# A new order of the work ahead of x1, in a decoder layer with sparse attention, gated DeltaNet and expert retrieval

## The chip, the cores and the metric

The kernel runs on all 8 cores of one Trainium2 chip. Each core computes 32 of the 256 tokens, and nothing is exchanged between cores. The metric is the device time of the slowest core. Three runs of the kernel before took 267.86, 269.22 and 271.33 us, so the median is 269.22 us.

## The reference, cut to what matters

One layer, width 1024, 256 tokens, float32:

```python
h = rmsnorm(x); proj = h @ w_in
o_a = nsa(...)        # 8 heads of 64, 2 groups: compressed (32 positions), selected and window branch
o_b = gdn(...)        # 4 heads of 128: conv of 4 taps + silu on q, k, v; chunks of 64
x = x + concat(o_a, o_b) @ w_out          # this sum is "x1"
x = x + peer(rmsnorm(x))                  # 8 heads, top 16 of 128 x 128 keys; rows of two 16384 x 1024 tables
# in gdn: m = I + strict lower (k*beta) @ k.T * decay;  u, w = solve(m, ...)
# in peer: act = gelu(x . u_tab[e]); out = sum(gate * act * v_tab[e])
```

With 256 tokens all key blocks are selected, so the selected and the window branch are both plain causal attention. A core needs keys, values and the DeltaNet state of all earlier tokens, so it computes k and v for all 256 positions itself.

## The kernel before, in words

**One table of jobs.** `job_list()` (L147) returns a list of jobs. Every engine walks through this list in its order (L533 on GpSimd, the loops over `JOBS` and `TAKEN` on the others) and does its own part of each job. TensorE (PE) writes job n into PSUM bank n modulo 8 and signals `ps_full`; VectorE (DVE) or ScalarE (ACT) reads the bank and signals `ps_free`. A job may start on PE when the job 8 places ahead of it has left its bank. As each engine keeps the list's order, a part that waits holds up all later parts on its engine.

**The jobs.** `ssq`, `rcol`: the norm. `kv1`: keys and values of the compressed branch and the DeltaNet gates. `k` (L607, 2 jobs of 16 matmuls of 256 columns) and `v` (one such job) with `v1` (L599, 2 jobs of 8 matmuls): DeltaNet's keys and values for all 256 positions, transposed; each is followed on DVE by a conv of 4 taps (L1082, L1084) and on ACT by a silu (L917, L978). `kx`, `kvv` (L615, 8 matmuls per half of the positions): keys and values of the other two branches; DVE rotates the keys (`rotate_keys`). `own` (L621): the core's 32 tokens, queries, gates and z; DVE norms and rotates the query (L1358 to L1096). `gq`, `gqt`: the DeltaNet query, with a conv of its own. `kk` (L654): the products k k', from which DVE builds the matrices that are to be inverted (L1268 to L1292). `windows()` (L1187) and `h1` (L775), `h1t`, `c2k`, `c2v`: the compressing network.

**The inverse.** The 8 matrices of 128 x 128 (2 chunks, 4 heads) are inverted by levels. `w32` and `p32`, levels 1 to 4, work on the 32 x 32 blocks of the diagonal: `w32` (L681) multiplies the block of A by the present inverse, 32 matmuls of 32 x 32; DVE masks the result (L1301); `p32` (L688) multiplies by the inverse again; DVE subtracts (L1296) and transposes (L1298). `w5`, `p5` and `w6`, `p6` (L713, L720) join blocks to 64 and to 128. Then the chain `r1`, `x`, `r0`, `og` (L729, L737 to L741, L746, L753) applies the inverse to the core's queries and ends in the output of DeltaNet, which DVE norms and gates (L1339 to L1347). `s`, `pt`, `o`, `sc`, `pct`, `oc` are the scores, transposed weights and outputs of attention. `ot` and `y` (L836) project 4 of 8 pieces each to x1: `y` 0 is the attention half, `y` 1 the DeltaNet half.

**After x1.** `q` (L854) and the lines to L873 find the 128 experts per token, GpSimd (POOL) gathers 32 tiles of 512 KB from each of two tables (L543), DVE takes the dot products (L1513) and PE sums the second table's rows (L899).

**Weights.** One buffer W of 26880 columns holds all weights by turns; SyncE (SP) issues all loads in one order (L402 to L434), and a load into a place in use waits for the `ps_full` of its last reader. The expert rows go into the same buffer.

## Time and profile before

| | |
|---|---|
| median of 3 runs | 269.22 us (267.86 to 271.33) |
| the profiled execution's own time | 268.55 us |
| its span on the slowest core (0) | 266.7 us (other cores 259.1 to 265.7) |
| PE busy | 187.6 us, 70%; 1857 passes and as many weight loads |
| DVE busy | 128.1 us, 48% |
| ACT, POOL busy | 43.1 us, 76.9 us |
| DMA | 67.51 MB, mean 253 GB/s |
| granted PE clock, mean per core | 0.717 to 0.763 |

The profile is of core 0, the slowest. Times are microseconds from the start of its span. A row of the timeline merges instructions of one line; what stands in brackets is how long the engine idled ahead of it, and what ended that. An fp32 matmul of the program shows as two passes, so x64 stands for 32 matmuls. "issue" is idle time for which the profile shows no releaser.

### The profile page before, as it was taken

The numbers are of one execution on the slowest core, as the hardware profiler recorded it, in microseconds if no ns is written. First come the engines' busy times: TensorE is split into PE (matmuls) and PEld (weight loads), VectorE is DVE, ScalarE is ACT, GpSimd is POOL, SyncE is SP. The second block draws the span as 40 slices with busy tenths as digits, with TensorE's granted clock in tenths as the row PEclk, the third lists the DMA queues.
The fourth block names the chain that finished last, engine by engine and source line by source line (L and its number), as shares of the span: only waits on it lengthen the run. The fifth ranks groups of instructions, "written<-read, shape, count | busy, mean of one in ns | idle before, by whom it ended". The sixth has DMA issues, their size and how long they took to land.

```text
span 266.7 us, 4607 instructions; the slowest of 8 cores (259.1 to 266.7 us)
## 1 busy us (share of the span) xinstructions
PE 187.6 (70%) x1857; PEld 120.1 (45%) x1857; DVE 128.1 (48%) x409; ACT 43.1 (16%) x100; POOL 76.9 (29%) x93
## 2 busy tenths in 40 slices
PE   8899999996966994899897100000598649965863
PEld 8689989873734682798464100000111001222520
DVE  1403867965590745623218783100499679900000
ACT  3435152230010076310012100200000000000000
POOL 3000002210100022000007077775177747745000
PEclk9999999999895997555699855555555555579979
DMA  7999999978594089980000169999999999999971
GB/s 191 333 349 343 328 354 323 334 251 315 167 305 167 2 267 318 332 349 2 0 2 9 25 197 274 324 336 345 317 336 318 332 338 314 340 323 329 315 271 51
DMA packets 13124, 67.51 MB, mean 253 GB/s; under 512 B 1584, under 2 KB 2608, under 8 KB 11440
## 3 DMA queue, kind: packets, MB, share of 16 engines
q0 software_dynamic: 9216, 33.56, 38.4%
q1 hardware_dynamic: 3888, 33.67, 38.0%
q8 instruction: 14, 0.23, 0.3%
q14 instruction: 6, 0.05, 0.1%
HBM read 66.90 MB, written 0.13 MB: 251 GB/s over the span
## 4 chain that ended last, share of the span: by engine, by line
PE 40%; POOL 13%; issue 12%; DVE 11%; another core or an unknown queue 10%; DMA 10%; ACT 3%; POOLq 0%; SPq 0%; DVEq 0%
POOL W L543 13%; PE PS L615 8%; PE PS L607 8%; DMA W<-in_v,E 7%; PE PS L599 3%; DMA E<-in_xt 2%; PE PS L836 2%; PE PS L621 2%; DVE E L1119 2%; PE PS L564 2%; DVE E L1084 1%; PE PS L854 1%; PE PS L628 1%; PE PS L820 1%
## 5 line engine op out<-in xcount | busy, mean ns | idle before, releaser
L890 PE MATMUL PS<-E 96*128 96x512 bf16 x64 | 32.5, 621 | 27.3 <-DVE E L1475 19.0
L1513 DVE SCALAR_TENSOR_TENSOR E<-W,PS 128x1024 f32<-128x1024 f32 x32 | 37.0, 1215 | 5.6 <-issue 4.3
L543 POOL DMA_INDIRECT W<-in_u,E x32 | 30.2, 945 | 22.5 <-issue 8.9
L543 POOL DMA_INDIRECT W<-in_v,E x32 | 30.0, 936 | 15.5 <-issue 12.4
L899 PE MATMUL PS<-W,E 128*32 128x256 f32 x256 | 23.4, 451 | 10.2 <-issue 5.1
L890 PEld LDWEIGHTS PS<-E 96*128 96x128 bf16 x64 | 4.6, 113 | 54.4 <-issue 42.5
L460 POOL TENSOR_TENSOR E<-E,MHALF 128x1 f32<-128x1 f32 (+4 forms) x8 | 6.6, 826 | 56.6 <-DVE E L1343 22.1
L615 PE MATMUL PS<-W,E 128*128 128x256 f32 (+1 forms) x96 | 22.1, 385 | 0.0
L607 PE MATMUL PS<-E,W 128*128 128x256 f32 x96 | 21.2, 379 | 0.0
L899 PEld LDWEIGHTS PS<-W,E 128*32 128x32 f32 x256 | 10.3, 124 | 23.7 <-issue 23.0
L615 PEld LDWEIGHTS PS<-W,E 128*128 128x128 f32 x96 | 17.9, 190 | 2.8 <-DMA W<-in_kv 0.3
L607 PEld LDWEIGHTS PS<-E,W 128*128 128x128 f32 x96 | 18.1, 190 | 2.4
L873 PE MATMUL PS<-C,E 128*32 128x16 f32 x64 | 1.7, 218 | 21.2 <-DVE E L1152 12.5
L1519 DVE TENSOR_TENSOR E<-X,PS 128x256 f32<-128x256 f32 x1 | 0.4, 421 | 30.6 <-PE PS L899 30.6
L479 POOL TENSOR_TENSOR E<-E,PR 128x256 f32<-128x256 f32 x2 | 1.4, 724 | 45.8 <-DVE E L1351 45.8
L1084 DVE SCALAR_TENSOR_TENSOR E<-E,PR 128x256 f32<-128x256 f32 (+1 forms) x36 | 13.1, 405 | 0.6
L1007 ACT ACTIVATE E<-PS 128x256 f32<-128x256 f32 (+5 forms) x23 | 8.4, 393 | 28.8 <-PE PS L564 20.0
L873 PEld LDWEIGHTS PS<-C,E 128*32 128x32 f32 x64 | 1.3, 148 | 21.6 <-issue 21.6
L1060 ACT ACTIVATE E<-E 128x8 f32<-128x8 f32 x4 | 0.8, 209 | 61.8 <-DVE E L1513 43.4
L1475 DVE COPY E<-PS 128x16 f32<-128x16 f32 x2 | 0.3, 175 | 19.9 <-remote 19.3
L564 PE MATMUL PS<-C,E 128*128 128x128 f32 (+2 forms) x39 | 7.8, 320 | 2.6 <-DVE E L1387 1.7
L599 PE MATMUL PS<-E,W 128*128 128x256 f32 x32 | 9.4, 458 | 0.0
(261 smaller groups left out, 280.1 us busy)
## 6 DMA issues: line engine op xcount, KB each, us to landing
W<-in_wq SPq DMA_DIRECT2D x2, 4096.0 KB, 22.6
W<-in_own SPq DMA_DIRECT2D x1, 4192.0 KB, 39.2
W<-in_gk SPq DMA_DIRECT2D x4, 1024.0 KB, 16.9
W<-in_w SPq DMA_DIRECT2D x2, 2048.0 KB, 16.3
W<-in_wout SPq DMA_DIRECT2D x1, 4096.0 KB, 18.0
W<-in_kv SPq DMA_DIRECT2D x1, 2048.0 KB, 23.8
W<-in_gq SPq DMA_DIRECT2D x1, 2048.0 KB, 44.6
W<-in_kv SPq DMA_DIRECT2D x1, 1056.0 KB, 8.6
```

The lines of the kernel that those rows point to most:

```text
L460: g.tensor_tensor(a, a, half, ALU.pow).then_inc(signal, 1)
L543: g.indirect_dma_start(ring(n), None, dram["u" if n < OWN else "v"], bass.IndirectOffsetOnAxis(EROW[:, t:t + 1], 0)).then_inc(row_in[n % R ...
L564: last = nc.tensor.transpose(b[0:n, at:at + parts], a, IDENT[0:parts, 0:parts])
L599: last = mm(b[:, 0:S], GK[3][:, c, T * P:(T + 1) * P], HT[:, c], start=c == 0, stop=c == DC - 1)
L607: last = mm(b[:, i * S:(i + 1) * S], GK[n][:, c, i * P:(i + 1) * P], HT[:, c], start=c == 0, stop=c == DC - 1)
L615: last = mm(b[:, 0:hi - lo], HT[:, c, T * P:(T + 1) * P], KVW[n][:, c, lo:hi], start=c == 0, stop=c == DC - 1)
L621: last = mm(b[rows(j), 0:OWNW], HT[:, c, OWN0:S], OWNWT[:, c, j], start=c == 0, stop=c == DC - 1)
L890: last = mm(PS[:, k + i, :], SELX[0:PARTS * OWN, n % PAIRS], HB[0:PARTS * OWN, i * 512:(i + 1) * 512], start=True, stop=True)
L899: last = mm(PS[rows(j), 2 * BSLOTS, 0:YW], COEFZ[:, t], ring(n)[:, j * YW:(j + 1) * YW], start=t == 0, stop=t == OWN - 1)
L1007: release(A(dst, src, ACT.Copy), *job)
L1084: ins = v.scalar_tensor_tensor(out[:, i], src[:, i, j:j + n], w[:, k, j:j + 1], out[:, i], ALU.mult, ALU.add)
L1513: v.scalar_tensor_tensor(JUNK[t % 2], ring(t), 1.0, PS[:, k:k + 2, :].rearrange("p k n -> p (k n)"), ALU.mult, ALU.mult, accum_out=DOTS[:, ...
```

## The change

The table in `job_list()` gets another order, and the loads of SP follow it. `v` is now four jobs of 8 matmuls, one per head, of which two stand between levels 1 and 2 and one each behind `p5` and `p6`; `kvv` moves back, `gq` forward. `vtok` transposes two heads for both halves, in place of four heads for one half. `w32` takes two 64 x 64 blocks of A (with zeros beside the 32 x 32 blocks, set once by POOL) in place of four of 32 x 32: 16 matmuls in place of 32. `windows()` runs on DVE behind `w32` 3 in place of `p32` 2. The second half of the query weights is loaded in four parts, behind `h1`, `v` 1, `v` 3 and `kvv` 1. The buffers are laid out anew.

```diff
@@ -146,26 +146,26 @@

...
-    jobs = [("ssq",), ("kv1", 0), ("rcol",), ("kv1", 1), ("k", 0), ("gcol",), ("gb", 0), ("gb", 1), ("k", 1), ("kx", 0), ("kvv", 0),
-            ("kk", 0), ("kk", 1), ("v", 0), ("kvct", 0), ("kvct", 1), ("kx", 1)]
+    jobs = [("ssq",), ("kv1", 0), ("rcol",), ("kv1", 1), ("k", 0), ("gcol",), ("gb", 0), ("gb", 1), ("k", 1), ("kx", 0),
+            ("kvct", 0), ("kvct", 1), ("kk", 0), ("kk", 1), ("kx", 1), ("gq",)]

     for step, fill in (
-            ([("w32", 1)], [("kvv", 1)]),
-            ([("p32", 1)], [("own",)]),
-            ([("w32", 2)], [("v1", 0)]),
-            ([("p32", 2)], [("gq",)]),
-            ([("w32", 3)], [("v1", 1)]),
-            ([("p32", 3)], [("qt",), ("gqt", 0), ("gqt", 1), ("h1",)]),
-            ([("w32", 4)], [("kt", 0), ("kt", 1), ("vtok", 0), ("vtok", 1)]),
-            ([("p32", 4)], [("h1t",), ("kc",), ("kq",), ("lq",)]),
-            ([("w5",)], [("s", 0), ("s", 1), ("c2k",), ("c2v",)]),
-            ([("p5",)], [("s", 2), ("s", 3), ("kct",)]),
-            ([("w6",)], [("pt", 0), ("pt", 1), ("sc",)]),
-            ([("p6",)], [("pt", 2), ("pt", 3)]),
-            ([("r1",)], [("o", 0), ("o", 1)]),
-            ([("x",)], [("o", 2), ("o", 3), ("pct",)]),
-            ([("r0",)], [("oc",)]),
-            ([("og",)], [("ot", 0), ("y", 0)])):
+            ([("w32", 1)], [("own",)]),
+            ([("p32", 1)], [("gqt", 0), ("gqt", 1), ("v", 0)]),
+            ([("w32", 2)], [("v", 1)]),
+            ([("p32", 2)], [("kt", 0), ("kt", 1), ("qt",), ("kq",), ("lq",)]),
+            ([("w32", 3)], [("kvv", 0)]),
+            ([("p32", 3)], [("h1",)]),
+            ([("w32", 4)], [("h1t",), ("s", 0), ("s", 1)]),
+            ([("p32", 4)], [("kvv", 1)]),
+            ([("w5",)], [("c2k",), ("c2v",), ("kc",), ("vtok", 0)]),
+            ([("p5",)], [("v", 2)]),
+            ([("w6",)], [("kct",), ("s", 2), ("s", 3)]),
+            ([("p6",)], [("v", 3)]),
+            ([("r1",)], [("sc",), ("pt", 0), ("pt", 1), ("o", 0)]),
+            ([("x",)], [("vtok", 1), ("pt", 2), ("pt", 3), ("o", 1)]),
+            ([("r0",)], [("pct",), ("o", 2), ("o", 3)]),
+            ([("og",)], [("oc",), ("ot", 0), ("y", 0)])):
         jobs += step + fill
...
-A0, B0 = 0, DC * 2 * GW
+Q0 = DC * 512
+B0 = Q0 + DC * GW
 C0 = B0 + DC * JJ * OWNW
-G0 = C0 + DC * 512
-E0 = G0 + DC * GW
 KV1W = 4 * DH + 2 * GH
-W_COLS = E0 + DC * KV1W
+K0 = C0 + DC * KV1W
+V0 = K0 + DC * 256
+W_COLS = V0 + DC * 768
 RING = W_COLS // D
...
         ITB = take(2 * NT * GH * BLK, QP_AT).rearrange("p (k n c) -> p k n c", k=2, c=BLK)
-        ACB, WB = (take(NT * GH * BLK, QP_AT + (2 + i) * NT * GH * BLK).rearrange("p (n c) -> p n c", c=BLK) for i in range(2))
+        WB = take(NT * GH * BLK, QP_AT + 2 * NT * GH * BLK).rearrange("p (n c) -> p n c", c=BLK)
...
         W5 = take(NT * GH * BLK, SQX_AT).rearrange("p (n c) -> p n c", c=BLK)
         W6 = take(NT * GH * HALF, SQX_AT + NT * GH * BLK).rearrange("p (n c) -> p n c", c=HALF)
+        ACB = take(NT * GH * HALF, SQX_AT + NT * GH * (BLK + HALF)).rearrange("p (n c) -> p n c", c=HALF)
         KX = take(GW, DL_AT).rearrange("p (h n) -> p h n", h=GH)
         RT1, NR1, D0, RT0 = (take(GH * OWN, DL_AT + GW + i * GH * OWN).rearrange("p (h t) -> p h t", h=GH) for i in range(4))
-        SM = [take(S, CV_AT + 4 * S + u * S) for u in range(4)]
+        SM = [take(S, NT * 4 * 2 * DH + u * S) for u in range(4)]
...
@@ -289,9 +295,9 @@
...
-        SQQ = take(GH * OWN, QP_AT + 4 * QPW).rearrange("p (h t) -> p h t", h=GH)
...
-        GQT, HS = (take(256, TMP2_AT + i * 256) for i in range(2))
+        GQT, HS = take(256), take(256, TMP2_AT)
...
-            sp.dma_start(flat(KVW[1]), dram["kv1"]).then_inc(kv_in[1], 16)
+            sp.dma_start(flat(KVW["kv1"]), dram["kv1"]).then_inc(kv_in["kv1"], 16)
             sp.dma_start(C[:, 0:NFIRST], dram["consts"][:, 0:NFIRST]).then_inc(load_in["first"], 16)
+            sp.dma_start(flat(GK[0]), dram["gk"][0]).then_inc(gk_in[0], 16)
             sp.dma_start(PR, dram["params"]).then_inc(load_in["params"], 16)
-            for i in range(3):
-                sp.dma_start(flat(GK[i]), dram["gk"][i]).then_inc(gk_in[i], 16)
-            sp.dma_start(flat(KVW[0]), dram["kv0"]).then_inc(kv_in[0], 16)
+            sp.dma_start(flat(GK[1]), dram["gk"][1]).then_inc(gk_in[1], 16)
+            sp.dma_start(flat(KVW["kx"]), dram["kx"]).then_inc(kv_in["kx"], 16)
             sp.dma_start(C[:, NFIRST:], dram["consts"][:, NFIRST:]).then_inc(load_in["consts"], 16)
-            sp.dma_start(flat(GK[3]), dram["gk"][3]).then_inc(gk_in[3], 16)
+            sp.dma_start(flat(GQW), dram["gq"]).then_inc(load_in["gq"], 16)
             sp.dma_start(L, dram["local"]).then_inc(load_in["local"], 16)
             sp.dma_start(OWNWT.rearrange("p c j n -> p (c j n)"), dram["own"]).then_inc(load_in["own"], 16)
-            sp.dma_start(flat(GQW), dram["gq"]).then_inc(load_in["gq"], 16)
+            sp.dma_start(flat(GK[2]), dram["gk"][2]).then_inc(gk_in[2], 16)
+            sp.dma_start(flat(KVW["kvv"]), dram["kvv"]).then_inc(kv_in["kvv"], 16)
+            sp.dma_start(flat(GK[3]), dram["gk"][3]).then_inc(gk_in[3], 16)

             full(sp, "k", 1)
             sp.dma_start(flat(W1[0]), dram["w1"][0]).then_inc(w1_in[0], 16)
             sp.dma_start(X, dram["x"]).then_inc(load_in["x"], 16)
             sp.dma_start(FG, dram["fg"]).then_inc(load_in["fg"], 16)
             sp.dma_start(flat(SUBK), dram["subk"]).then_inc(load_in["subk"], 16)
-            full(sp, "kvv", 1)
+            full(sp, "kx", 1)
             sp.dma_start(flat(W1[1]), dram["w1"][1]).then_inc(w1_in[1], 16)
-
             full(sp, "own")
             sp.dma_start(flat(WOUT), dram["wout"]).then_inc(load_in["wout"], 16)

             full(sp, "h1")
-            sp.dma_start(flat(WQ[1]), dram["wq"][1]).then_inc(wq_in[1], 16)
-            full(sp, "v1", 1)
             sp.dma_start(flat(WQ[0]), dram["wq"][0]).then_inc(wq_in[0], 16)
+            for n, reader in enumerate((("h1",), ("v", 1), ("v", 3), ("kvv", 1))):
+                full(sp, *reader)
+                at = slice(n * 2 * D, (n + 1) * 2 * D)
+                sp.dma_start(flat(WQ[1])[:, at], dram["wq"][1][:, at]).then_inc(wq_in[1], 16)
...
                 g.memset(m, 0.0).then_inc(s["inv_zero"], 1)
+            full(pool, "ssq")
+            g.memset(ACB, 0.0).then_inc(s["acb_zero"], 1)
...
-                elif kind == "v1":
-                    pe.wait_ge(gk_in[3], 16)
+                elif kind == "v":
+                    pe.wait_ge(gk_in[2 + T // 2], 16)
                     for c in range(DC):
-                        last = mm(b[:, 0:S], GK[3][:, c, T * P:(T + 1) * P], HT[:, c], start=c == 0, stop=c == DC - 1)
-                    end(last)
-                elif kind in ("k", "v"):
-                    n = a[0] + (2 if kind == "v" else 0)
-                    pe.wait_ge(gk_in[n], 16)
+                        last = mm(b[:, 0:S], GK[2 + T // 2][:, c, T % 2 * P:(T % 2 + 1) * P], HT[:, c], start=c == 0, stop=c == DC - 1)
+                    end(last)
...
                 elif kind == "vtok":
-                    pe.wait_ge(s["silu_ready"], 5)
-                    transposes(b, [CV[:, 4 + h, T * P:(T + 1) * P] for h in range(GH)])
...
                     for n in range(NT * GH):
-                        for r in map(rows, range(NBLK)):
+                        for r in (slice(0, HALF), slice(HALF, P)):
                             last = mm(b[r, n * BLK:(n + 1) * BLK], ACB[r, n], ITB[r, 1, n], start=True, stop=True)
...
-                    for i in (1, 0):
-                        pe.wait_ge(wq_in[i], 16)
+                    pe.wait_ge(wq_in[0], 16)
+                    pe.wait_ge(wq_in[1], 64)
...
                     evacuated(act, *job)
+                    act.wait_ge(s["acb_zero"], 1)
                     for k in range(NBLK):
                         r = slice(k * BLK, (k + 1) * BLK)
-                        A(ACB[r, T * GH:(T + 1) * GH], AM[r, T, :, r], ACT.Copy).then_inc(s["acb_ready"], 1)
+                        A(ACB[r, T * GH:(T + 1) * GH, k % 2 * BLK:(k % 2 + 1) * BLK], AM[r, T, :, r], ACT.Copy).then_inc(s["acb_ready"], 1)
...
-                elif kind == "v1":
-                    act.wait_ge(s["conv_ready"], 4 + T)
-                    A(CV[:, 6 + T], CV[:, 6 + T], ACT.Silu).then_inc(s["silu_ready"], 1)
-                elif kind in ("k", "v"):
-                    if job != ("k", 0):
-                        silu(a[0] + (2 if kind == "v" else 0))
+                elif kind == "v":
+                    act.wait_ge(s["conv_ready"], 3 + T)
+                    A(CV[:, 4 + T], CV[:, 4 + T], ACT.Silu).then_inc(s["silu_ready"], 1)
+                elif kind == "k" and T == 1:
+                    silu(1)
...
-                    if kind == "gq":
+                    if kind == "h1":
...
-                    for h in range(GH):
-                        ins = A(VB[:, T, h], b[:, h * P:(h + 1) * P], ACT.Copy, scale=vscale[:, T, h:h + 1])
+                    for n in range(4):
+                        h, t = 2 * T + n // 2, n % 2
+                        ins = A(VB[:, t, h], b[:, n * P:(n + 1) * P], ACT.Copy, scale=vscale[:, t, h:h + 1])
                     release(ins, *job)
```

**PE, from the first to the last product of level 2 and on.** L681 in the kernel before (L691 after) is `w32`, L688 (L698) `p32`. Before:

```order
L681 MATMUL PS<-E 32x32 x32
L615 MATMUL PS<-W,E 128x256 x8
L688 MATMUL PS<-E 32x32 x32
L621 MATMUL PS<-W,E 32x262 x32
L681 MATMUL PS<-E 32x32 x32
L599 MATMUL PS<-E,W 128x256 x8
L688 MATMUL PS<-E 32x32 x32
L628 MATMUL PS<-W,E 35x256 x16
L681 MATMUL PS<-E 32x32 x32
```

After:

```order
L691 MATMUL PS<-E 64x32 x16
L631 MATMUL PS<-W,E 32x262 x32
L698 MATMUL PS<-E 32x32 x32
L645 MATMUL PS<-C,E 128x35 x4
L611 MATMUL PS<-E,W 128x256 x8
L691 MATMUL PS<-E 64x32 x16
L611 MATMUL PS<-E,W 128x256 x8
L698 MATMUL PS<-E 32x32 x32
L576 MATMUL PS<-C,E 128x128 x5
```

`own` (L621, L631) now stands between `w32` 1 and `p32` 1, and the value projections (L599, L611) on both sides of `w32` 2; `gq` (L628) has gone ahead of the stretch.

**PE, from `w6` to the start of `x`.** L713 (L723) is `w6`, L720 (L730) `p6`, L729 (L739) `r1`, L737 (L747) the start of `x`. Before:

```order
L713 MATMUL PS<-E 64x64 x8
L564 MATMUL PS<-C,E 128x128 x4
L796 MATMUL PS<-E 128x32
L720 MATMUL PS<-E 64x64 x8
L564 MATMUL PS<-C,E 128x128 x4
L729 MATMUL PS<-E 128x32 x4
L820 MATMUL PS<-E 128x64 x4
L737 MATMUL PS<-E 128x32
```

After:

```order
L611 MATMUL PS<-E,W 128x256 x8
L723 MATMUL PS<-E 64x64 x8
L576 MATMUL PS<-C,E 128x32
L820 MATMUL PS<-E 128x256 x2
L730 MATMUL PS<-E 64x64 x8
L611 MATMUL PS<-E,W 128x256 x8
L739 MATMUL PS<-E 128x32 x4
L806 MATMUL PS<-E 128x32
L576 MATMUL PS<-C,E 128x128 x4
L830 MATMUL PS<-E 128x64 x2
L747 MATMUL PS<-E 128x32
```

A value projection now stands ahead of `w6` and ahead of `r1`; `sc` (L796, L806), two transposes and the first output product stand between `r1` and `x`.

**DVE, at the end of the chain.** L1327 (L1337) reads `x`, L1415 (L1425) `oc`, the rows L1339 to L1347 (L1349 to L1357) are the norm of `og`, L1446 (L1456) adds `y` to x. Before:

```order
L1441 SCALAR_TENSOR_TENSOR E<-PS,E 128x64
L1415 SCALAR_TENSOR_TENSOR E<-PS,E 128x64 x2
L1339 TENSOR_SCALAR E<-PS,E 128x128
L1341 TENSOR_TENSOR E<-E 128x128
L1342 TENSOR_REDUCE E<-E 128x1
L1343 TENSOR_SCALAR E<-E 128x1
L1345 SCALAR_TENSOR_TENSOR E<-E,PR 128x128
L1347 TENSOR_TENSOR E<-E 128x128
L1446 TENSOR_TENSOR X<-X,PS 128x256 x2
```

After:

```order
L1451 SCALAR_TENSOR_TENSOR E<-PS,E 128x64
L1349 TENSOR_SCALAR E<-PS,E 128x128
L1351 TENSOR_TENSOR E<-E 128x128
L1352 TENSOR_REDUCE E<-E 128x1
L1353 TENSOR_SCALAR E<-E 128x1
L1355 SCALAR_TENSOR_TENSOR E<-E,PR 128x128
L1357 TENSOR_TENSOR E<-E 128x128
L1425 SCALAR_TENSOR_TENSOR E<-PS,E 128x64 x2
L1456 TENSOR_TENSOR X<-X,PS 128x256 x2
```

The read of `oc` has gone from ahead of the norm of `og` to behind it.

## Rows read from the trace of the kernel before

**Rows 1.** The page, part 2: granted PE clock and DMA share, 40 slices of 6.67 us.

```profile
PEclk9999999999895997555699855555555555579979
DMA  7999999978594089980000169999999999999971
```

**Rows 2.** Stages: stretch, length, busy us of each engine (x instructions), clock, DMA share, GB/s.

```profile
135.20:152.80 17.60, 10.61 (x161) 6.65 (x160) 10.40 (x53) 3.31 (x10) 4.78 (x7) 0.95 0.06 14
152.80:266.70 113.90, 57.12 (x368) 15.93 (x368) 48.41 (x126) 2.57 (x7) 60.15 (x64) 0.62 0.90 296
```

**Rows 3.** Timeline of PE: start, us, engine, line, operation, out<-in, count [idle before <-releaser].

```profile
54.96 0.75 PE L681 MATMUL PS<-E 32*32 32x32 f32 x64
...
68.63 4.00 PE L599 MATMUL PS<-E,W 128*128 128x256 f32 x16
...
82.57 0.31 PE L681 MATMUL PS<-E 32*32 32x32 f32 x4 [5.02 <-issue]
82.81 5.43 PE L599 MATMUL PS<-E,W 128*128 128x256 f32 x16
...
89.36 3.66 PE L775 MATMUL PS<-W,E 128*32 128x256 f32 x64
...
107.86 1.94 PE L713 MATMUL PS<-E 64*64 64x64 f32 x16 [0.77 <-DVE E L1310]
...
114.02 1.89 PE L729 MATMUL PS<-E 128*128 128x32 f32 x8
...
117.45 0.58 PE L737 MATMUL PS<-E 128*128 128x32 f32 x2
...
120.83 1.95 PE L820 MATMUL PS<-E 128*128 128x64 f32 x8
...
127.14 3.64 PE L836 MATMUL PS<-W,E 128*32 128x256 f32 x32 [0.46 <-ACT E L1007]
...
132.21 1.93 PE L836 MATMUL PS<-W,E 128*32 128x256 f32 x32 [0.46 <-ACT E L1007]
```

**Rows 4.** The page, part 3: DMA queue of instructions, packets, MB, share.

```profile
q8 instruction: 14, 0.23, 0.3%
```

**Rows 5.** Timeline of DVE, columns as in Rows 3.

```profile
42.93 0.29 DVE L1268 SCALAR_TENSOR_TENSOR E<-PS,C 128x128 f32<-128x128 f32 x1 [1.33 <-PE PS L654]
...
51.76 0.31 DVE L1292 STREAM_TRANSPOSE E<-E 128x128 f32<-128x128 f32 x1
...
60.90 0.42 DVE L1096 TENSOR_TENSOR E<-E 128x256 f32<-128x256 f32 x1
...
68.23 0.36 DVE L1358 TENSOR_SCALAR E<-PS,E 128x134 f32<-128x134 f32 x1 [4.35 <-ACT E L1030]
...
71.25 0.29 DVE L1096 TENSOR_TENSOR E<-E 128x128 f32<-128x128 f32 x1
...
72.67 0.42 DVE L1224 TENSOR_TENSOR E<-PS,E 128x256 f32<-128x256 f32 x1 [0.68 <-PE PS L599]
...
73.52 1.53 DVE L1084 SCALAR_TENSOR_TENSOR E<-E,PR 128x256 f32<-128x256 f32 x3
...
76.77 2.93 DVE L1187 TENSOR_TENSOR E<-E,PR 64x480 f32<-64x480 f32 x3
...
92.54 2.29 DVE L1084 SCALAR_TENSOR_TENSOR E<-E,PR 128x32 f32<-128x32 f32 x12
...
126.40 0.35 DVE L1339 TENSOR_SCALAR E<-PS,E 128x128 f32<-128x128 f32 x1 [0.56 <-DVE E L1415]
...
128.65 0.29 DVE L1347 TENSOR_TENSOR E<-E 128x128 f32<-128x128 f32 x1
...
134.72 0.43 DVE L1450 TENSOR_TENSOR E<-X,FG 128x256 f32<-128x256 f32 x1
```

**Rows 6.** Timeline of ACT, the load of a function table ahead of the exponential.

```profile
101.64 1.28 ACT L1037 ACT_TABLE_LOAD   x1
```

**Rows 7.** DMA issues: count, KB each, median us to landing.

```profile
W<-in_own SPq DMA_DIRECT2D x1, 4192.0 KB, 39.2
```

56 lines of the change are left out of this document (31 added, 25 removed).

## The prediction

> **What bounds the kernel now.** I read the page's slices first [rows 1], then the stages [rows 2], then the timelines of PE and DVE [rows 3, 5].
>
> The run has two parts. From 152.8 us on the DMA is busy 90% of the time until the end, 113.9 us: the gather of the expert rows bounds this part, and nothing in it changes [rows 2]. The stretch ahead of it, from x1 (DVE's product with the norm's gain, L1450, at 134.72) to the first gather at 152.8, is 18.1 us of work that the change leaves alone [rows 2, 5]. So the end stands 132.0 us behind L1450, and **the whole question is when L1450 starts**.
>
> Ahead of it PE is nearly always busy until some 100 us: there the sum of PE's work and its gaps decides. From then on a chain of short, dependent steps decides: `w6` at 107.86, `r1` at 114.02, `x` at 117.45, `y` 0 at 127.14, `y` 1 at 132.21 [rows 3]. In this part PE has half its clock (1.2 GHz in place of 2.4), as the slices of 5 in the PEclk row show [rows 1]. The same 16 matmuls of `y` take 3.64 us in it and 1.93 us after it [rows 3].
>
> A second limit: PE stops for 5.02 us at 77.5 in the midst of `w32` 3, though the rest of the same job needs nothing new [rows 3]. The instruction queue brought 14 packets and 0.23 MB, 16 KB each [rows 4]; PE ran 1857 passes and as many weight loads, some 265 instructions per packet, or 64 matmuls. I read the stop as PE having run out of instructions while the DMA was full. Fewer instructions and quicker succession of short matmuls are what it hangs on. The Trainium skill, "Runtime: NRT & Kernel Launch", section "Instruction fetch mechanics", calls the cost of a 16 KiB boundary mostly hidden; the trace disagrees here with its 5.02 us, and by that page the 2.8 us of such stops in the sum below would not be there.
>
> **Part one: up to level 1.** `w32` 1 starts at 54.96 [rows 3]. It needs `kk`'s chain on DVE, 42.93 to 52.07 = 9.1 us [rows 5], and PE reached it late because a value projection stood ahead. Now `kvv` 0 no longer stands ahead of `kk`: DVE, which had waited 1.33 us for that product, starts at 41.6 and ends at 50.7. PE is free by then, as `kx` 1 and `gq` end at about 49. So level 1 starts at **50.8, 4.2 us earlier**. The loads allow it: `own` came 39.2 us after its issue at 7.5, at 46.7 [rows 7]; 1 MB less now lies ahead of it, so about 43.6, and it is needed at 51.3.
>
> **Part two: levels, to `r1`.** The stretch took 59.1 us, 54.96 to 114.02 [rows 3]. The PE work that is left for it is about 39 us by the durations below, because `gq` is done by then. But DVE decides at level 2, because its work keeps the table's order. `own` ends on PE at 55.2 (like `h1`, 32 matmuls, 3.7 us [rows 3], and 262 columns wide) and DVE starts on it at 55.8. Then come: `own` 3.3 (68.23 to 71.54), `p32` 1 0.9, the key rotation 1.7, the query's conv 3.3 (0.7 and 2.3 us of its two groups and the reads ahead of them), `v` 0 2.4 (72.67 to 75.05), `w32` 2 0.4 [rows 5]. That is 12.0 us, to 67.8. PE has finished `v` 1 at 63.7: **a new wait of 4.1 us**. Behind it DVE does `v` 1 2.4, `p32` 2 0.9, two small reads 0.4, `w32` 3 0.4 and `windows()` 3.8 [rows 5], to 75.7; `h1` waits for that and takes 3.66 [rows 3], to 79.4. Then on PE: `w32` 4, `h1t`, two scores, `p32` 4 2.3; `kvv` 1 3.5; `w5`, `c2`, `kc`, `vtok` 0, `p5` 2.3; `v` 2 3.5; `w6` 1.0 (half of 1.94, at full clock [rows 3]). Sum 92.0. `p6` waits for ACT, where the copy of `w6` stands behind the silu of `v` 2 and that behind the conv: 2.3 us more. `p6` 1.0 and `v` 3 3.5 give 98.8.
>
> Added: stops for instructions. `h1`, `w32` 4 and `p32` 4 are 80 matmuls in 5 us, against 7 us and more per 64 around the stop at 77.5; I take 2.8 us for the two boundaries in `h1` to `p5` (between 0 and the 10 us of two stops of 5.02). Also added: half clock behind the new wait. After 5.02 us of idleness the projection took 5.43 us, not 4.00 [rows 3], a loss of 1.4 us; I take 2.4 us, since the second wait, at `w6`, may cost some too (between 0 and 7 us: 3.5 us for either of `v` 2 and `v` 3 at half clock). Together **`r1` starts at 104.0, 10.0 us before its 114.02**.
>
> The levels' product on 64 x 64 pieces has no row of its own. It was 64 passes in 0.68 us, 10.6 ns each; 32 passes at that pace are 0.34 us. Dear end: one 64 x 64 piece at a time as in `w6`, 121 ns at half clock and 61 at full, 1.9 us [rows 3]. For four levels this is between 1.4 us gained and 4.9 lost. I take 0.45 us each, near the first, since two pieces lie on different rows and columns; it is in the sum. The Trainium skill, "TensorEngine Tiling (Array Packing)", section "Tiling Modes", counts 16 tiles of 32 x 32 and 4 of 64 x 64, so bigger tiles run fewer at a time; by that the product costs its old 0.68 us and the sum would be 0.9 us more. POOL's zeroing of A's pieces runs at 10 us, where POOL has nothing else.
>
> **Part three: `r1` to L1450.** Before 114.02 to 134.72, 20.7 us [rows 3, 5]. Now, from the end of `v` 3, all at the half clock of the rows:
> - DVE's read and conv of `v` 3 2.4; ACT's silu, `r1` copy and then a table load of 1.28 [rows 6], since silu and exponential alternate now; `sc`'s exponential; a copy; the first output product waits for all that: 5.7 us until it is done
> - `x` 3.4 (117.45 to 120.83 [rows 3])
> - `vtok` 1, two transposes, `o` 1: 2.4
> - `r0` 1.6, `pct`, `o` 2 and 3 1.3, `og` 1.1
> - the norm of `og` 2.6 (126.40 to 128.94 [rows 5]), which now stands ahead of `oc`'s read on DVE, 0.5; before, `y` 0 hid it
> - `ot` 0 and its copy 0.9, `y` 0 3.64 [rows 3], warm-up and `ot` 1 with copy 1.5, `y` 1 1.93 [rows 3], the sum on DVE 0.5
>
> Sum 27.1 us, **6.4 us more than before**. Most of it is the wait of the first output product and the norm of `og` ahead of `y` 0.
>
> **The sum.** 10.0 - 6.4 = 3.6 us earlier. The profiled execution took 268.55 us, 1.85 more than its span; 265.0 us follows for it. The median of the runs is 0.67 us above it, so about **265.5 us**.
>
> Costed at nothing: the last 2 MB of query weights, issued at the end of `v` 3 near 104. At some 330 GB/s they are in by 113, and `q` starts about 132. If `v` 3 came 20 us late, they would be waited for. The new order of loads moves the value weights back to 50 us and more; they are needed at 56. SP's wait for `own` ahead of the output weights ends earlier than it did (67.7).
>
> **The rivals.**
> - *The clock stays up.* For it: `v` 2 and `v` 3 are dense and stand in the chain, where the old one had only small products. Against: `w6`, `p6`, `r1` and `x` kept PE busy before and had half clock throughout [rows 1, 3]. If it holds, `r1` 0.9, `x` 1.7, `r0` 0.8, `y` 0 1.7 and the smaller ones 2 fall away, with the 2.4 of part two: 9.5 us more, 256 us.
> - *Slower: PE is starved of instructions between level 3 and `p5`.* The DMA, which ran dry around 65 and after 80 us [rows 1], is now full until about 100, because the loads no longer wait. If each of the four boundaries there costs the 5 us of the old stop less what the DVE waits cover, 4 us more follow, and with the clock then low over `v` 2 and `v` 3 another 7 us, of which 1.4 are in the sum already: 9.6 over the forecast, 275 us. It decides once the stops sum to over 6 us.
> - *The change doesn't do what it says.* The fill between the chain's steps brings its own DVE and ACT work, which stands in the chain; what PE gains, DVE takes, and L1450 comes when it came: 269 us, 266 to 272.
>
> **The numbers.** Chances: forecast 0.50, clock stays up 0.25, starved 0.15, nothing 0.10. The forecast's own range is 261 to 270 by the bounds above. The range that holds 8 in 10 reaches into both sides: 256.5 to 273.5 us. Two per cent, 5.4 us, is about what can be told from no change. Faster than 263.8: the clock case and a fifth of the forecast, 0.35. Slower than 274.6: the starved case with a trace of the forecast, 0.16. Within: 0.49.
>
> **What will show it.** In the changed kernel's profile: `w32` 1 at 51; PE idle some 4 us ahead of `p32` 2 with DVE as releaser; "issue" gaps at `h1` to `p5`; `r1` at 104; a table load on ACT between `r1`'s copy and `sc`; DVE's norm of `og` over before `y` 0 starts; half clock from about 104 to `y` 0; 18.1 us from L1460 to the first gather and 113.9 from there. The prediction is wrong if the gather part changes its length, or if the clock row shows 9 between `r1` and `y`.

## The result, and the profile after

The changed kernel took **279.67 us** (median of 4 runs, 277.85 to 280.04), beside 269.8 us for the kernel before. The ratio is **1.032** (95% interval 1.022 to 1.043): slower by some 10 us. The forecast was 265.5 us, the range 256.5 to 273.5. The profiled execution took 277.85 us, its span on the slowest core (3) is 276.0 us. In some executions the cores of one die show a lower granted clock and the time is longer; the times of the experiments below leave these out, but the profiles of `e6`, `e13` and `e18` are of such executions.

Slices of the page of the changed kernel, 40 of 6.9 us, answering to [rows 1]:

```profile
PEclk9999999989658998685589955555555555577997
DMA  6999999999930598180000019999999999999960
```

There is a new dip to 5 between 69 and 83 us, and the 8 6 8 5 5 8 9 9 from 104 on is a clock that goes up and down. Stages of the same core, columns as in [rows 2]:

```profile
71.20:84.90 13.70, 9.88 (x126) 8.95 (x127) 8.16 (x18) 1.55 (x5) 0.56 (x1) 0.50 0.50 178
143.80:162.00 18.20, 11.09 (x165) 6.98 (x163) 10.83 (x54) 3.42 (x10) 4.89 (x7) 0.94 0.05 13
162.00:276.00 114.00, 56.74 (x368) 16.82 (x368) 48.81 (x126) 2.46 (x7) 60.02 (x64) 0.60 0.90 296
```

From 71.2 to 84.9 us the granted clock was 0.50 throughout. On all eight cores such a stretch begins at 68.6 to 72.3 us: on five within PE's wait ahead of `p32` 2, on two less than 0.1 us and on core 0 1.7 us behind it. It lasts 6.9 to 10.3 us on cores 0, 2, 5 and 7 and 13.6 to 13.7 us on cores 1, 3, 4 and 6. Behind x1 it is 18.2 and 114.0 us, against 18.1 (134.72 to 152.80) and 113.9 before: all that is lost lies ahead of x1. Timeline of PE, core 3, columns as in [rows 3]:

```profile
53.39 1.30 PE L691 MATMUL PS<-E 64*64 64x32 f32 x32 [1.64 <-DVE E L1302]
...
65.37 3.72 PE L611 MATMUL PS<-E,W 128*128 128x256 f32 x16
72.56 1.08 PE L698 MATMUL PS<-E 32*32 32x32 f32 x64 [3.46 <-issue]
...
76.59 1.06 PE L691 MATMUL PS<-E 64*64 64x32 f32 x16
80.12 1.06 PE L691 MATMUL PS<-E 64*64 64x32 f32 x16 [2.46 <-issue]
81.11 5.57 PE L625 MATMUL PS<-W,E 128*128 128x256 f32 x16
86.61 0.75 PE L698 MATMUL PS<-E 32*32 32x32 f32 x64
87.33 3.66 PE L785 MATMUL PS<-W,E 128*32 128x256 f32 x64
90.92 1.12 PE L691 MATMUL PS<-E 64*64 64x32 f32 x32
...
108.70 1.87 PE L730 MATMUL PS<-E 64*64 64x64 f32 x16 [1.70 <-issue]
110.50 6.23 PE L611 MATMUL PS<-E,W 128*128 128x256 f32 x16
116.56 0.97 PE L739 MATMUL PS<-E 128*128 128x32 f32 x8
...
121.67 0.63 PE L830 MATMUL PS<-E 128*128 128x64 f32 x4 [3.44 <-issue]
...
129.58 1.81 PE L830 MATMUL PS<-E 128*128 128x64 f32 x8
...
135.55 0.45 PE L576 MATMUL PS<-C,E 128*128 128x128 f32 x1 [2.43 <-issue]
136.45 3.41 PE L846 MATMUL PS<-W,E 128*32 128x256 f32 x32 [0.46 <-ACT E L1017]
...
141.30 1.93 PE L846 MATMUL PS<-W,E 128*32 128x256 f32 x32 [0.46 <-ACT E L1017]
```

What to see, from the top: `w32` 1 is early. PE waits 3.46 us ahead of `p32` 2 (L698). Behind that wait the clock is low: the projection `kvv` 0 (L625) takes 5.57 us, where the same sixteen passes of `v` 1 (L611) took 3.72 ahead of it. In between `w32` 3 is torn in two by 2.46 us for which the profile shows no releaser; the packet of instructions that holds its second half, which starts at 80.12, began its transfer at 77.72. `v` 3 runs at half clock from its start (6.23). `w32` takes 1.12 us at full clock, not 0.75 as in [rows 3].

DVE's timeline shows what ended the wait for `p32` 2, and what stands ahead of `y` 0:

```profile
70.53 1.59 DVE L1095 SCALAR_TENSOR_TENSOR E<-E,PR 128x256 f32<-128x256 f32 x3
72.04 0.42 DVE L1311 TENSOR_TENSOR E<-PS,C 128x256 f32<-128x256 f32 x1
...
132.53 0.35 DVE L1349 TENSOR_SCALAR E<-PS,E 128x128 f32<-128x128 f32 x1 [0.75 <-PE PS L766]
...
134.98 0.47 DVE L1425 SCALAR_TENSOR_TENSOR E<-PS,E 128x64 f32<-128x64 f32 x2
...
143.81 0.42 DVE L1460 TENSOR_TENSOR E<-X,FG 128x256 f32<-128x256 f32 x1
```

The mask of `w32` 2 (L1311) comes right behind the conv of `v` 0 (L1095), as forecast, and `oc`'s read (L1425) comes behind the norm of `og` (L1349 on). ACT, between `r1`'s copy (L986) and the exponential of `sc`:

```profile
119.18 0.42 ACT L989 ACTIVATE E<-E 128x256 f32<-128x256 f32 x1 [6.87 <-DVE E L1095]
119.50 0.26 ACT L986 ACTIVATE E<-PS 128x128 f32<-128x128 f32 x1
119.78 1.28 ACT L1055 ACT_TABLE_LOAD   x1
121.07 0.23 ACT L1055 ACTIVATE E<-E 128x32 f32<-128x32 f32 x1
```

**By stage.** Single cores differ by up to 6 us in a stage, so I took each job's first matmul on every core and the mean over the 8 cores of the profiled execution (us; "x1" is the start of L1450, now L1460). The table counts from a moment that lies 0.2 to 0.3 us ahead of the start of the span, alike in every row, so that a difference is not touched by it; lines of the profile count from the span's start. The first two rows are the result: 4.4 us ahead at `w32` 1, 2.2 at `h1`, 1.2 behind at `r1`, 8.4 behind at x1. The other rows belong to the experiments below.

| | `w32` 1 | `p32` 2 | `h1` | `w5` | `r1` | `y` 0 | x1 | first gather |
|---|---|---|---|---|---|---|---|---|
| before | 56.6 | 71.3 | 86.2 | 95.3 | 110.8 | 123.9 | 131.7 | 149.7 |
| after | 52.2 | 70.6 | 84.0 | 94.2 | 112.0 | 132.3 | 140.1 | 158.2 |
| 32 x 32 product | 52.0 | 69.2 | 80.0 | 91.1 | 109.5 | 129.9 | 137.8 | 155.9 |
| `oc` first | 52.4 | 70.3 | 84.1 | 94.3 | 112.7 | 130.6 | 138.0 | 156.1 |
| `x` next | 52.4 | 70.3 | 84.1 | 94.3 | 112.1 | 131.7 | 139.8 | 157.8 |
| `v` early | 52.3 | 71.1 | 84.8 | 102.1 | 115.3 | 134.6 | 142.3 | 160.4 |
| those four | 52.3 | 69.5 | 79.9 | 97.8 | 111.3 | 128.0 | 135.3 | 153.6 |
| output weights late | 53.1 | 71.7 | 83.7 | 93.9 | 112.4 | 132.8 | 140.5 | 158.6 |
| boundaries shifted | 53.5 | 72.2 | 82.8 | 93.0 | 111.8 | 132.1 | 139.8 | 157.8 |
| 8 fillers | 53.4 | 74.9 | 82.9 | 93.2 | 110.3 | 130.8 | 138.8 | 156.8 |
| 4 fillers | 53.0 | 71.6 | 79.9 | 91.0 | 108.7 | 128.9 | 136.5 | 154.5 |
| clock held | 52.7 | 71.2 | 79.5 | 90.4 | 106.8 | 124.0 | 130.1 | 148.4 |
| held, `oc` first | 52.5 | 70.6 | 78.9 | 89.7 | 105.3 | 121.0 | **126.9** | 144.9 |
| before, 64 x 64 | 56.4 | 70.5 | 84.2 | 93.5 | 108.9 | 122.0 | 129.6 | 147.6 |
| the same again | 56.7 | 70.6 | 83.7 | 93.1 | 108.4 | 121.5 | 129.0 | 147.1 |
| before, shifted | 58.0 | 75.5 | 87.3 | 96.8 | 111.5 | 124.6 | 131.9 | 150.0 |
| before, 64 x 64, held | 56.6 | 71.0 | 82.8 | 92.3 | 111.1 | 124.9 | 130.7 | 148.8 |
| mixed order | 52.4 | 66.3 | 80.0 | 95.8 | 111.6 | 124.7 | 132.1 | 150.4 |
| mixed, 64 x 64 | 53.3 | 67.6 | 79.3 | 94.6 | 110.4 | 123.5 | 130.9 | 148.9 |
| mixed, held | 52.7 | 67.8 | 79.5 | 95.7 | 111.7 | 123.1 | 129.2 | 147.5 |

### The profile page after: what moved, and what is told of

Same layout as the page of the kernel before. It is cut to its first block, busy times and chain, and to the rows that moved or that the text cites. A ratio compares the mean times of both kernels' runs of the same rounds, so it can differ in the third digit from the quotient of the medians.

```text
span 276.0 us, 4363 instructions; the slowest of 8 cores (267.9 to 276.0 us)
## 1 busy us (share of the span) xinstructions
PE 191.4 (69%) x1729; PEld 124.7 (45%) x1729; DVE 129.0 (47%) x410; ACT 48.6 (18%) x105; POOL 77.6 (28%) x94
## 4 chain that ended last, share of the span: by engine, by line
PE 50%; issue 25%; DVE 11%; DMA 10%; ACT 1%; POOL 1%; POOLq 0%; another core or an unknown queue 0%; SPq 0%; DVEq 0%
PE PS L900 8%; DMA W<-in_v,E 7%; PE PS L611 6%; PE PS L625 6%; PE PS L618 5%; DMA E<-in_xt 3%; PE PS L909 3%; DVE E L1523 2%; PE PS L691 2%; PE PS L846 2%; PE PS L576 2%; PE PS L631 2%; PE PS L864 1%; PE PS L785 1%; PE PS L698 1%
## 5 line engine op out<-in xcount | busy, mean ns | idle before, releaser
L900 PE MATMUL PS<-E 96*128 96x512 bf16 x64 | 32.5, 621 | 20.5 <-issue 18.4
L625 PE MATMUL PS<-W,E 128*128 128x256 f32 (+1 forms) x96 | 24.2, 408 | 0.0
L909 PEld LDWEIGHTS PS<-W,E 128*32 128x32 f32 x256 | 11.3, 125 | 22.5 <-issue 20.3
L883 PE MATMUL PS<-C,E 128*32 128x16 f32 x64 | 1.7, 218 | 28.2 <-DVE E L1173 14.8
L625 PEld LDWEIGHTS PS<-W,E 128*128 128x128 f32 x96 | 19.2, 204 | 3.4 <-DMA W<-in_kv 0.4
L611 PE MATMUL PS<-E,W 128*128 128x256 f32 x64 | 17.4, 432 | 0.0
L611 PEld LDWEIGHTS PS<-E,W 128*128 128x128 f32 x64 | 13.6, 219 | 2.4
L618 PE MATMUL PS<-E,W 128*128 128x256 f32 x64 | 14.1, 379 | 0.0
L1095 DVE SCALAR_TENSOR_TENSOR E<-E,PR 128x256 f32<-128x256 f32 (+1 forms) x36 | 13.4, 407 | 0.7
L618 PEld LDWEIGHTS PS<-E,W 128*128 128x128 f32 x64 | 12.1, 190 | 1.6
```

The lines of the kernel that those rows point to most:

```text
L611: last = mm(b[:, 0:S], GK[2 + T // 2][:, c, T % 2 * P:(T % 2 + 1) * P], HT[:, c], start=c == 0, stop=c == DC - 1)
L618: last = mm(b[:, i * S:(i + 1) * S], GK[T][:, c, i * P:(i + 1) * P], HT[:, c], start=c == 0, stop=c == DC - 1)
L625: last = mm(b[:, 0:n], HT[:, c, T * P:(T + 1) * P], KVW[kind][:, c], start=c == 0, stop=c == DC - 1)
L900: last = mm(PS[:, k + i, :], SELX[0:PARTS * OWN, n % PAIRS], HB[0:PARTS * OWN, i * 512:(i + 1) * 512], start=True, stop=True)
L909: last = mm(PS[rows(j), 2 * BSLOTS, 0:YW], COEFZ[:, t], ring(n)[:, j * YW:(j + 1) * YW], start=t == 0, stop=t == OWN - 1)
L1095: ins = v.scalar_tensor_tensor(out[:, i], src[:, i, j:j + n], w[:, k, j:j + 1], out[:, i], ALU.mult, ALU.add)
```

## The experiments

The runs were made in five batches on three chips; each batch had the kernel before beside it. Its medians are 268.77 us for `e1` to `e4`, 271.70 (of two runs) for `e5` to `e8`, 272.91 for `e9` to `e12`, 273.23 for `e13` to `e16` and 272.08 (of three runs) for `e17` and `e18`. Times are compared within a batch and stages across all; where few runs are left, their number is given.

Two limits follow. The changed kernel itself was not run again beside them, so a ratio of a later batch is not to be set against its 1.032: nearly the same kernel, `e10`, has 1.023 there. And the stretch behind the first gather is not the same everywhere. Its mean over the cores is 113.9 us before and 114.1 after, but 112.3 to 117.4 in the experiments, for instance 117.0 in `e16` and 116.5 in `e17`. So what is gained at x1 shows only in part in the time, and no run shows why.

### The change's parts, one at a time

**`e1_product32`: the 32 x 32 product back in the changed kernel.**

```diff
-                        for r in (slice(0, HALF), slice(HALF, P)):
+                        for r in map(rows, range(NBLK)):
```

> The changed kernel with the levels' first product back on 32 x 32 pieces (32 matmuls in place of 16), all else as changed. In the changed kernel's trace the 64 x 64 form took about 1.1 us per product at full clock, where the 32 x 32 form took 0.68 to 0.75 us before. Theory 'the wide product costs': four levels give 4 x 0.4 = 1.6 us back, some 278 us for the changed kernel's 279.7, and the waits for instructions come elsewhere, since 256 instructions more are to be fetched. Theory 'it is all in the order': no difference beyond 1 us. Theory 'instructions are what it starves of': slower by 2 us or more, since the level stretch holds a packet more.

275.26 us, ratio 1.026 (1.017 to 1.035); x1 2.3 us earlier. Four times the product's own price, 0.37 us (1.12 against 0.75), would be 1.5. But 2.6 us are gained between `p32` 2 and `h1` alone, and there the packet of instructions that began 12 to 13 us late on four cores of the changed kernel (see below) began 4.6 to 5.9 us late on all eight. The same wide product alone in the order before does the opposite:

**`e5_before_wide`: the kernel before, with the 64 x 64 product.**

```diff
-                        for r in map(rows, range(NBLK)):
+                        for r in (slice(0, HALF), slice(HALF, P)):
...
-                        A(ACB[r, T * GH:(T + 1) * GH], AM[r, T, :, r], ACT.Copy).then_inc(s["acb_ready"], 1)
+                        A(ACB[r, T * GH:(T + 1) * GH, k % 2 * BLK:(k % 2 + 1) * BLK], AM[r, T, :, r], ACT.Copy).then_inc(s["acb_ready"], 1)
```

> The kernel before with the levels' first product on 64 x 64 pieces and nothing else. Theory 'the wide product costs where it stands': 0.35 to 0.4 us more PE time for each of four levels, 1.5 us slower than before, near 271 us. Rival, 'it costs by way of the instruction stops': with 256 instructions fewer the packets' boundaries fall elsewhere, and the time moves by 2 to 4 us either way while the products themselves account for 1.5 us.

269.73 us beside 271.70; x1 2.1 us *earlier* than before. One edit, opposite signs: the product's own price, which is a loss here, can't be what moved x1 in this order. As the kernel before had two runs only, there is no interval, and the run was repeated:

**`e15_before_wide2`: the same kernel again, in more rounds.**

> The order before with the 64 x 64 product once more, for its interval. If its 2 us at x1's norm are real for the slowest core, the ratio to before is 0.985 to 0.993; if the one profile and the few runs were luck, it is 1.00, as for the kernel before with its boundaries shifted (0.996).

269.81 us beside 273.23, ratio **0.990 (0.984 to 0.996)**. The gain is real, if small. It shows on four cores (0, 2, 4, 6): there `w32` 3 to `p32` 3 takes 4.7 us, in place of 7.0 to 11.3 before, and x1 comes at 123.3 to 125.9; on the others it stays at 132 to 134.6. On these four cores the packet due at 64 to 68 us began 2.2 to 2.7 us late, on the others 8.3 to 9.3. Half the instructions in `w32` went with a gain where that stop fell away; why it did so on four cores only is not shown.

**`e2_oc_first`: `oc` ahead of `og`.**

```diff
-            ([("r0",)], [("pct",), ("o", 2), ("o", 3)]),
-            ([("og",)], [("oc",), ("ot", 0), ("y", 0)])):
+            ([("r0",)], [("pct",), ("o", 2), ("o", 3), ("oc",)]),
+            ([("og",)], [("ot", 0), ("y", 0)])):
```

> The changed kernel with oc ahead of og, as before the change. Theory 'DVE's norm of og stands ahead of oc's read and so of y 0': y 0 starts some 3 us earlier, the norm of og is hidden behind it, 276.5 to 277 us. Rival, 'the end of the chain is set by the DeltaNet half': y 1 waits for the same norm anyway and nothing is gained beyond 1 us.

277.01 us, ratio 1.028 (1.015 to 1.042); from the second half of `og` to `y` 0 it is 1.5 us in place of 4.7 on core 3, and x1 comes 2.1 us earlier. So DVE's norm ahead of `oc` costs some 2 us, as the prediction had it.

**`e3_x_next`: `sc`, `pt` 0 and 1 and `o` 0 behind `x`.**

```diff
-            ([("r1",)], [("sc",), ("pt", 0), ("pt", 1), ("o", 0)]),
-            ([("x",)], [("vtok", 1), ("pt", 2), ("pt", 3), ("o", 1)]),
+            ([("r1",)], []),
+            ([("x",)], [("sc",), ("pt", 0), ("pt", 1), ("o", 0), ("vtok", 1), ("pt", 2), ("pt", 3), ("o", 1)]),
```

> The changed kernel with sc, the two transposes and the first output product moved from between r1 and x to behind x. Theory 'the first output product waits for an ACT table load and a copy, and x behind it': x starts some 2 us sooner after r1, but the moved work then stands ahead of r0, so 1 to 2 us are gained, 278 us. Rival, 'the chain had slack there': no difference.

278.17 us, ratio 1.034 (1.022 to 1.045); the part of `x` that needs `r1` starts 2.4 us earlier, `r0` 0.5 and x1 0.3. The wait only moves behind `x`: a miss.

**`e4_v_early`: `v` 2 and `v` 3 ahead of `w5`.**

```diff
-            ([("w32", 4)], [("h1t",), ("s", 0), ("s", 1)]),
-            ([("p32", 4)], [("kvv", 1)]),
+            ([("w32", 4)], [("h1t",), ("s", 0), ("s", 1), ("v", 2)]),
+            ([("p32", 4)], [("kvv", 1), ("v", 3)]),
```

> The changed kernel with the value projections of heads 2 and 3 taken out of the chain's end: v 2 behind the scores after w32 4, v 3 behind kvv 1. Theory 'a projection between the steps costs its PE time, its conv on DVE and its silu with a table switch on ACT ahead of the step's own copy': the waits ahead of p6 (about 2 us) and behind r1 (about 2 us) go, and at half clock v 3 cost 6.2 in place of 3.7 us: 5 to 7 us gained, 273 to 275 us. Rival, 'the projections hold the clock up in the chain': with them gone the steps from w6 on run at half clock as before the change, and the gain is under 2 us.

279.86 us, ratio 1.041 (1.032 to 1.051). The chain from `w6` to `r1` is 4.4 us shorter, but `w5` comes 7.9 us later.

**`e6_all_four`: the four edits of `e1` to `e4` together.**

> The changed kernel with all four undone together: product on 32 x 32 pieces, oc ahead of og, x right behind r1, value projections 2 and 3 early. Theory 'separate costs add': 4.4 us from the product, 2.2 from oc, 1.5 from x, nothing from the projections: 271.5 us. Rival, 'the end of the chain still has the attention work that the projections pushed back': the sum is not reached, 274 us or more.

One run is left for the time, 272.14 us, beside 269.86 and 273.54: it decides nothing. By the stages `r1` comes at 111.3, no earlier than before, and x1 3.6 us later than before. On cores 0 and 1 of this profile the granted clock was 0.81 for long stretches; on the other six x1 comes at 134.3, 2.6 us later than before. With the start won and the four parts undone, the changed table is still behind at x1. Something else holds it.

### Loads and the place of the instruction packets

PE's instructions come in packets of 16 KB. The trace of the kernel before has 3846 of them and 15 packets (one behind the span's end), that of the changed one 3591 and 14, so a packet holds some 256, and where PE goes on behind the stops of 5.02 us (before) and 2.46 us (after) a new count of 256 begins. For each core I compared the moment when PE had run past a boundary, so that a place was free, with the moment when the packet's transfer began. In the changed kernel the packet that falls due at 63 us began 12 to 13 us late on four cores (1, 3, 4, 6) and 4.4 to 6.3 us late on the others; before, 2 to 4 us. Those four alone have a stop in `w32` 3, of 1.96 to 2.74 us. `p32` 2 to `h1` was 15.0 us on those four and 11.9 on the others.

**`e7_wout_late`: the 4 MB of output weights loaded behind `h1`.**

```diff
-            full(sp, "own")
-            sp.dma_start(flat(WOUT), dram["wout"]).then_inc(load_in["wout"], 16)
-
             full(sp, "h1")
+            sp.dma_start(flat(WOUT), dram["wout"]).then_inc(load_in["wout"], 16)
```

> The changed kernel with the load of the output weights (4 MB) put behind h1 in place of behind own, so that it isn't queued when PE asks for the packet of instructions near 63 us. Theory 'the packet waits behind queued loads': its way of 12 us on five of eight cores shortens to under 6 us, the stop in w32 3 goes, and p32 2 to h1 takes some 10.5 in place of 13.4 us; 2 to 3 us faster, 277 us. Rival, 'the stop is not from the loads': nothing moves there. Theory 'the half clock behind the wait on DVE is the cost there': the stretch shortens by the stop alone and kvv 0 still takes over 5 us.

278.40 us beside 271.70. The packet began 2.4 to 8.5 us late, no core has the stop in `w32` 3, and `p32` 2 to `h1` is 11.7 to 12.4 us on all cores, 12.0 on the mean in place of 13.4. x1 is unchanged. So without the stop 12.0 us remain, and the granted clock is still 0.50 for 10.2 to 10.3 us from within the wait on: later loads bring the packet earlier, but it isn't the main thing.

**`e10_after_shifted` and `e11_before_shifted`: all boundaries nearly half a packet earlier, in either order.**

```diff
-                    warm(b, 13)
+                    for _ in range(32):
+                        mm(b[0:1, 0:1], ONES[0:1, 0:1], ONES[0:1, 0:1], start=True, stop=True)
+                    warm(b, 10)
```

> The changed kernel, with 32 one-column matmuls and 10 warm-up matmuls in the first job in place of 13 warm-up matmuls: no order changes, but every boundary between instruction packets falls 116 instructions earlier in PE's work, nearly half a packet of 256. If the place of the boundaries decides how long PE stops between p32 2 and h1, the 13.4 us of that stretch become 10.5 to 12, r1 comes 1 to 3 us before 112.0 and x1's norm 1 to 2 us before 140.1. If the time comes from the DVE wait, the half clock and the work alone, all stages stay within 1 us and the ratio stays at 1.03.

> The kernel before with the same 32 one-column matmuls and three warm-up matmuls less. If the place of the boundaries matters in general, w5 (95.3) and r1 (110.8) move by 1 to 3 us either way and the time by 0.5 to 1 per cent; if not, every stage stays within 0.7 us and the ratio is 1.00. It is also the measure for the kernel with the 64 x 64 product in the order before: if this one gains 2 us as well, that gain was one of place, not of the product.

279.5 us, ratio 1.023 (1.013 to 1.033), x1 0.3 us earlier on the mean; and 271.40 us beside 272.91, ratio 0.996 (0.993 to 1.000), x1 0.2 us later. Inside the changed order 2.8 us are gained between `p32` 2 and `h1`, 1.6 lost ahead of it and 1.0 behind, to `r1`. So the place moves single stages by 1 to 3 us, but not the kernel: about what separates `e1` and `e5`, not the 10 us.

### The clock

**`e12_warm_wait`: 8 matmuls of 512 columns, overwritten by the job's own, in the wait ahead of `p32` 2.**

```diff
                 elif kind == "p32":
+                    if T == 2:
+                        for _ in range(8):
+                            mm(b, ONES, HT[:, 0:2].rearrange("p c t -> p (c t)"), start=True, stop=True)
                     evacuated(pe, "w32", T)
```

> The changed kernel with 8 matmuls of 512 columns, whose results are overwritten, in PE's idle time ahead of p32 2, where it waits 3.5 us for DVE. They take 3.4 us at full clock, so p32 2 still starts at 70.6. If the half clock that follows that wait is a main part of the excess of 5.6 us between p32 2 and h1, the clock stays at its upper level up to kvv 0, that product takes 4.0 us in place of 5.57, the level's small products are near 1.1 in place of 1.3, and h1 comes 2 us before 84.0, x1's norm up to 2 us before 140.1. If the clock is not held by them or PE stops for instructions in place of that, h1 stays within 1 us of 84.0. If they come at half clock they take 6.8 us and p32 2 comes 3 us late.

277.46 us, ratio 1.017 (1.008 to 1.025). PE, core 3, and the stretch of the wait with columns as in [rows 2]:

```profile
65.41 3.72 PE L611 MATMUL PS<-E,W 128*128 128x256 f32 x16
68.97 7.03 PE L696 MATMUL PS<-E,ONES 128*128 128x512 f32 x16
75.93 0.75 PE L701 MATMUL PS<-E 32*32 32x32 f32 x64
...
69.00:84.00 15.00, 14.86 (x218) 9.84 (x220) 11.10 (x27) 2.75 (x8) 1.17 (x2) 1.00 0.69 241
```

The eight took 7.03 us, near the dear one of the two lengths that I had given, though at full clock (the stretch was granted 1.00); 16 passes of 256 columns take 3.72 us, so 16 of 512 could not take 3.4. So `p32` 2 came 4.3 us later; **yet `h1` came 1.1 us earlier.** From `p32` 2 to `h1` it is 8.0 us on the mean. The forecast had 7.8.

**`e16_warm_half`: four of them** (here and below `keep(b, n)` is n matmuls of ONES with 512 columns of the constants).

```diff
                 elif kind == "p32":
+                    if T == 2:
+                        keep(b, 4)
                     evacuated(pe, "w32", T)
```

> The changed kernel with 4 matmuls of 512 columns (3.5 us) in the wait ahead of p32 2 in place of 8. If half clock and late packet behind that wait are the whole excess, p32 2 starts near 71 as in the changed kernel, h1 8 us later at 79, r1 at 107.5 and x1's norm at 136, 4 us before 140.1, ratio 1.015. If 3.5 us of work don't hold the clock, or the packet still comes 12 us late, h1 stays at 82 to 84 and x1's norm at 139 to 140.

Timeline of PE, core 0:

```profile
70.69 3.60 PE L585 MATMUL PS<-C,ONES 128*128 128x512 f32 x8
74.24 0.75 PE L704 MATMUL PS<-E 32*32 32x32 f32 x64
...
76.94 1.12 PE L695 MATMUL PS<-E 64*64 64x32 f32 x32 [0.27 <-DVE E L1312]
77.99 3.72 PE L629 MATMUL PS<-W,E 128*128 128x256 f32 x16
81.64 0.75 PE L704 MATMUL PS<-E 32*32 32x32 f32 x64
82.53 3.66 PE L791 MATMUL PS<-W,E 128*32 128x256 f32 x64
```

The work behind the wait is the same as above, `kvv` 0 takes 3.72 in place of 5.57, and `w32` 3 is in one piece. `h1` comes 4.1 us and x1 3.6 us earlier than in the changed kernel. The packet due at 63 us is now 4.4 to 5.2 us late on all cores: the longest delays went too. No core has 0.50 between 60 and 98 us any more. Two runs are left for the time, 272.28 and 274.34 us, beside 273.23. x1 is still 4.8 us later than before, so the stages give no reason for equal times, and two runs don't settle it.

**`e13_after_kept`: the clock held through the whole chain.** 4 of these ahead of `p32` 2, 2 ahead of `p6`, 3 of `o` 0, 1 each of `r0` and `og`, 2 of `ot` 0.

```diff
                 elif kind == "p6":
+                    keep(b, 2)
                     evacuated(pe, "w6")
...
+                    if a[0] == 0:
+                        keep(b, 3)
                     evacuated(pe, "pt", a[0])
```

> The changed kernel with matmuls of 512 columns (0.88 us each at full clock, results overwritten) in PE's waits: 4 ahead of p32 2, 2 ahead of p6, 3 ahead of the first output product, 1 each ahead of r0 and og, 2 ahead of ot 0. If the half clock of r1 to y 0 can be held off so, r0, og, the output products and y 0 run at twice the pace, and x1's norm starts 6 to 8 us before 140.1, of which 3 come from p32 2: 133, ratio 1.00. If the clock falls all the same, the added matmuls run at half clock too, and x1's norm is at 138 to 141. If the chain is bound by DVE and ACT and not by PE's clock, the clock row shows full speed and x1's norm is still at 137.

x1 comes at 130.1, **10.0 us earlier** than in the changed kernel, though cores 4 and 5 were granted 0.81 from 91 to 151 us; on the other six it comes at 128.8. One run is left for the time, 268.97 us beside 273.23. PE in core 1, which took 265.5 us:

```profile
101.92 1.14 PE L737 MATMUL PS<-E 64*64 64x64 f32 x16
102.99 3.72 PE L615 MATMUL PS<-E,W 128*128 128x256 f32 x16
...
108.05 2.74 PE L585 MATMUL PS<-C,ONES 128*128 128x512 f32 x6
111.61 0.66 PE L841 MATMUL PS<-E 128*128 128x64 f32 x4 [0.81 <-ACT E L1029]
...
117.00 1.00 PE L841 MATMUL PS<-E 128*128 128x64 f32 x8
...
123.38 1.93 PE L858 MATMUL PS<-W,E 128*32 128x256 f32 x32 [0.46 <-ACT E L1029]
```

`p6` 1.14 for 1.87, `v` 3 3.72 for 6.23, the output products 1.00 for 1.81, `y` 0 1.93 for 3.41: every one at the upper level. From `h1` to x1 it takes 50.6 us in place of 56.1, fillers and all.

**`e17_kept_oc_first`: the same, with `oc` ahead of `og`.**

```diff
-            ([("r0",)], [("pct",), ("o", 2), ("o", 3)]),
+            ([("r0",)], [("pct",), ("o", 2), ("o", 3), ("oc",)]),
...
                     if a[0] == 0:
-                        keep(b, 2)
+                        keep(b, 1)
                         evacuated(pe, "oc")
```

> The changed kernel with the held clock (matmuls of 512 columns in the waits ahead of p32 2, p6, the first output product, r0, og and ot 0) and oc ahead of og. If the two gains add, x1's norm comes 2 us before the 130.1 of the held clock alone, at 128, and with cores at full clock the time is near 268, ratio 0.98. If oc's place only mattered because the half clock made the tail long, x1's norm stays at 129.5 to 130.5.

**266.33 us (three runs) beside 272.08, ratio 0.982 (0.966 to 0.998).** The interval lies below 1, but does not settle a gain of 2 per cent. x1 comes at 126.9: the two gains add (10.0 and 2.1; together 13.2). The mean span of the cores is 10.8 us shorter than in the changed kernel. Its page shows one short dip, the 7 near 115 us, until the search behind x1; on three cores the clock was at 0.50 once between 110 and 118 us:

```profile
PEclk9999999999999999979999555555555555899957
```

**`e14_before_kept`: one filler each ahead of `w6`, `p6`, `r1`, `x`, `r0`, `og`, `ot` 0, in the order before with the 64 x 64 product.**

```diff
                 elif kind == "w6":
+                    keep(b, 1)
                     evacuated(pe, "p5")
```

> The order before with the 64 x 64 product, and one matmul of 512 columns in PE's wait ahead of each of w6, p6, r1, x, r0, og and ot 0. If these hold the clock up from 100 us on, the 27.3 us of half clock shrink, y 0 takes 1.93 in place of 3.64, and x1's norm comes 3 to 6 us before 129.6. If they only add PE time (7 x 0.88 at full or 1.76 at half clock) to a chain that PE bounds, it comes 3 to 9 us later.

Both happened, by core. In core 5 the clock was back when the fillers ahead of `ot` 0 and `y` 0 ran:

```profile
115.08 1.12 PE L576 MATMUL PS<-C,ONES 128*128 128x512 f32 x2
...
116.78 1.93 PE L847 MATMUL PS<-W,E 128*32 128x256 f32 x32 [0.46 <-ACT E L1019]
```

In core 3 the fillers ran at half clock up to there:

```profile
102.39 0.21 PE L712 MATMUL PS<-E 32*32 32x32 f32 x2 [1.85 <-issue]
...
111.56 2.05 PE L576 MATMUL PS<-C,ONES 128*128 128x512 f32 x2
...
128.40 1.91 PE L576 MATMUL PS<-C,ONES 128*128 128x512 f32 x2
```

On five cores x1 comes at 122.9 to 129.0 (the span is 251.3 us on core 5), on three (0, 3, 4) at 137.1 to 143.9. The slowest core sets the time: 269.53 and 272.86 us in two runs, beside 273.23. A filler of 0.88 us costs 1.9 at half clock, so in a chain that PE bounds it pays or harms, depending on whether the clock was up when it began. In core 3 the granted clock falls at 102.5 us, at the end of the stop of 1.85 us for instructions in `p5`, where no filler can stand.

### A mixed order

**`e8_hybrid` and `e9_hybrid_wide`: the change's start, `own`, `v` 0 to 2, `kvv` 0, `h1`, `v` 3 and `kvv` 1 one by one in the eight gaps of the levels, and the order before from `w5` on;** with the 32 x 32 and the 64 x 64 product.

```diff
+            ([("w32", 1)], [("own",)]),
+            ([("p32", 1)], [("v", 0)]),
+            ([("w32", 2)], [("v", 1)]),
+            ([("p32", 2)], [("v", 2)]),
+            ([("w32", 3)], [("kvv", 0)]),
+            ([("p32", 3)], [("gqt", 0), ("gqt", 1), ("h1",)]),
+            ([("w32", 4)], [("kt", 0), ("kt", 1), ("qt",), ("v", 3)]),
+            ([("p32", 4)], [("h1t",), ("kvv", 1), ("kq",), ("lq",), ("vtok", 0)]),
```

> A new table on the changed kernel's buffers and loads, product on 32 x 32 pieces: the start of the changed kernel up to w32 1, then one projection or h1 in each of the eight gaps of the levels (own, v 0, v 1, v 2, kvv 0, h1, v 3, kvv 1), the query's conv on DVE behind level 3 in place of ahead of level 2, and from w5 on the order of the kernel before. Theory 'two things ate the gain, DVE's work ahead of level 2 and the attention work pushed behind r1': w32 1 stays 4.4 us earlier than before, PE does not wait at level 2, and r1 to y 0 takes 13 us as before; 264 to 267 us. Rival, 'PE's work up to w5 is what it is, and stops for instructions take the rest': 268 to 271 us.

> The mixed order (the change's start, one dense product in each gap of the levels, the end of the order before) with the 64 x 64 product kept, where the mixed order alone had 32 x 32. If the wide product helps by itself, as it did in the order before (x1's norm 2.1 us earlier), x1's norm starts near 130, 2 us ahead of the mixed order's 132.1, and the ratio to before is 0.99. If its gain there was only that the stops for instructions fell elsewhere, it can come out anywhere from 130 to 135, with the ratio 0.99 to 1.01.

272.63 us beside 271.70, and 272.68 beside 272.91 (ratio 0.997, 0.992 to 1.002). The lead of 6 us at `h1` is gone at `w5`: until there PE's work is the same in any order, and all dense work has been done by then.

**`e18_hybrid_kept`: the second with 4 fillers ahead of `kct`, and one ahead of each step as in `e14`.**

```diff
                 elif kind == "kct":
+                    keep(b, 4)
                     pe.wait_ge(s["kcr_ready"], 1)
```

> The mixed order with the 64 x 64 product and the same matmuls ahead of kct (4, where PE waits 3.9 us for DVE and the clock then falls), w6, p6, r1, x, r0, og and ot 0 (1 each). If the clock holds on all cores, as it does in the changed order and did in four of eight cores in the order before, the chain from p6 to x1's norm takes 19 us in place of 23.3, and x1's norm comes 3 to 5 us before 130.9: 126 to 128, ratio 0.98. If the clock falls on some cores, x1's norm comes 8 us later there, and the slowest core gets slower, ratio above 1.00.

x1 at 129.2, 1.7 us earlier. Cores 6 and 7 were granted 0.81 from 58 to 151 us; on the other six x1 comes at 127.1, 3.8 us earlier. One run is left for the time, 266.78 us beside 272.08, so for this order the gain in time stays open.

## Why the prediction was wrong

- **Part one, `w32` 1 4.2 us earlier: right.** 4.4 us on the mean (56.6 to 52.2).
- **Part two, to `p32` 2: nearly right.** A wait of 4.1 us for DVE was forecast; the trace has 3.46 with the mask of `w32` 2 as the last thing ahead of it. `w32` 1 to `p32` 2 took 18.4 us against 17 or so. The small miss has two parts: the product, 0.45 us in the sum and 1.12 at full clock, 1.30 in core 3 behind 1.64 us of idleness; and `own`, which on cores 1, 2, 3 and 5 ran in part at a granted clock of 0.50 and took 5.17 us in core 3 in place of 3.7.
- **Part two, `p32` 2 to `h1`: the step that failed.** Forecast 67.9 to 75.7, 7.8 us; measured 13.4 on the mean, 14.8 on core 3. The sum had the wait but all work behind it at full clock but for 2.4 us in all ("half clock behind the new wait"), and put its 2.8 us of stops for instructions behind `h1`. Four fillers in the wait bring the stretch to 8.3 us on every core: 5.1 us come with that wait. On the four cores with a late packet the excess over 8.3 is 6.7 us, on the others, which have no stop, 3.6, and 3.7 in `e7`, where no core has one; so the half clock is about 3.6 and the stop of 2.46 and its like another 3 where it occurs.
- **`h1` to `r1`: the length was right, in part by luck.** Forecast 28.3 us (75.7 to 104.0), measured 28.0. The 2.4 us for half clock are there: `v` 3 took 6.23 us. But of the 2.8 us put down for stops core 3 had 0.30, core 0 had 2.22 and the others none over 0.15. What filled their place on core 3 was work priced too low: `w5` to `v` 2 took 3.9 us in place of 2.3, `p6` 1.87 in place of 1.0.
- **Part three: right in size.** 6.4 us more than before were forecast, 7.2 measured on the mean. `r1` to x1 27.1 forecast; measured 28.1 on the mean and 27.2 on core 3 (116.6 to 143.81). Half clock throughout was forecast; on core 3 it was full from 115.6 to 122.4 us, and `r1` took 0.97 in place of 1.89. The table load of 1.28 and the norm ahead of `oc` are where they were put, and `oc` first gives back 2.1 us.
- **Behind x1: right.** 18.1 us to the first gather and 114.0 from there.
- **The base.** The forecast's baseline was core 0, which needed 59.1 us from `w32` 1 to `r1`; the mean over the cores is 54.2, and core 0 owed its excess largely to a late packet: one began at 63.17, 7.7 us late, where cores 1 to 6 had 1.0 to 3.3, PE stopped for 2.06 us in `own`, and `p32` 1 to `p32` 2 took 12.8 us, against 8.8 or 8.9 on those six. What the new order took away from core 0 was to some part that accident, and the new order has its own on other cores. A gain counted from it is 4.9 us too good.

Sum on the means: x1 was forecast at 131.7 - 3.6 = 128.1 and came at 140.1. Of these 12.0 us, 5.6 are `p32` 2 to `h1`, 4.9 the base, 1.3 `w32` 1 to `p32` 2, 1.0 part three, and all else together is -0.8. On the slowest core, which sets the time, x1 was forecast at 134.72 - 3.6 = 131.1 and came at 143.81. Of these 12.7 us, 7.0 are `p32` 2 to `h1`, 2.6 the later start of `w32` 1, 2.1 `w32` 1 to `p32` 2, and the rest is 1.0.

**The rivals.** "Starved" (275 us) had the right sign and both ingredients, a full DMA with late packets and half clock over dense work; it put them between level 3 and `p5`, and at 0.15 it had too little weight. But it was to decide only with stops of over 6 us, and core 3 had 2.46 in `w32` 3 and 0.30 behind. So it came near the time more by the half clock, which fell one stage earlier than it said, than by the stops that it counted. "The clock stays up" did not happen by itself; with the clock held x1 came 10.0 us earlier, near its price of 9.5. That the totals agree is luck in part: the price was 7.1 us behind `r1` and 2.4 ahead, measured are 4.8 behind `r1`, fillers included, and 5.1 at `p32` 2 to `h1`. So what the forecast got wrong is mostly not the work of the new order, but the clock at which it runs and the place of the stops. The Trainium skill, "TensorE: Matmul & The Clock Gate", section "HAM oscillation — how this bites in real kernels", tells of tiles that each start cold behind a wait for data; `kvv` 0 with its 5.57 us behind 3.46 of waiting is that case, with DVE in the place of the DMA, and the trace agrees: the granted clock fell to 0.50 within that wait, at 71.2 us.

What stays open: why one packet starts 12 us late on some cores and 4 on others. Its delay fell with later loads (to at most 8.5 us in `e7`), with fillers (5) and with the 32 x 32 product (at most 5.9 in `e1`), so it depends on the DMA, on the wait and on where the boundaries lie; none alone was shown to be its cause. The fillers changed the packet's delay and the clock together; what keeps the two apart is `e7`, with no stop and the half clock still there.

## What to carry to other kernels

When an order puts a new wait in front of dense matmuls, price the work behind it at half clock, not only the wait. Overwritten 512-column matmuls in such waits are cheap where the clock is still up (3.6 us of them in `e16` gave 3.6 us at x1), and costly where it is already down; put them in the first wait, and don't let them exceed it: eight of them, 7.03 us in the wait of 3.46, gave 1.3 us. Compare stages on the mean over all cores before taking a stop of the slowest core as a gain to be had.

## What the runs showed of the hardware

- A two-pass fp32 matmul of 512 columns takes 0.88 us at full clock (16 passes, 7.03 us) and about 1.9 us in the chain at half clock (111.56 and 128.40 in `e14`).
- A PE that the profile shows busy can have half its clock: before, core 1 was granted 0.50 from 104 to 124 us with PE busy for 18.95 of the 20.0 us; in `e13` it was granted 1.00 in the same stretch, with 17.95 us busy.
- At full clock the 16 products on 64 x 64 pieces take 1.12 us per level where the 32 on 32 x 32 blocks take 0.75, with half the instructions.
- The granted clock fell to 0.50 on all eight cores in or shortly behind the wait ahead of `p32` 2 (at 68.6 to 72.3 us), and on none of them there once matmuls filled it (`e12`, `e16`).
- On some cores of a die the granted clock was 0.81 for a long stretch (cores 4 and 5 in `e13`, 91 to 151 us).
- Silu and exponential in turn cost ACT 1.28 us each time; the changed order has loads at 91.45, 93.03, 102.09, 108.62, 111.03 and 119.78, and the last of these stands in the chain.
